# One fp32 copy of x on chip, split anew for each use and turned in place, in a decoder block on eight cores

## The chip, the cores and the metric

The program runs on the 8 cores of one Trainium2 chip. All cores run the same instructions, each for its own 64 of the 512 tokens; there is no exchange between cores. The time is the device time of the slowest core in microseconds.

## The reference

One decoder block for x of 512 tokens by 2048 features, fp32 in and out. Heads are 8 of 128 on each branch.

```
h = RMSNorm(x)
[qA,kA,vA,zA, qB,kB,vB,zB, gA,gB] = h @ W_in          # one projection
yA = MoBA(qA,kA,vA; T5 bias) * silu(zA)               # blocks of 256 keys: own block causal, past one selected
yB = Retention(qB,kB,vB) * silu(zB)                   # rotated q, k, decay by distance, y normed per head
x += (sigmoid(gA) * yA@W_A + sigmoid(gB) * yB@W_B) @ W_o
x += sigmoid(RMSNorm(x) @ W_pg) * (p @ W_pp)
out = RMSNorm(x)
```

## The kernel before

**What each core does.** Keys and values are needed for all tokens, everything else for the core's own 64. Retention keys are computed for all tokens in fp32 precision out of three matmul passes: each operand is split into a high part (rounded to the fp32r format) and a low part (the rest), and `passes` (L805 to L808) multiplies hi by hi, hi by lo, lo by hi. Attention keys and all values are never built. Instead the own queries are folded with the key weights and multiplied with x (`scores_a`), and the probabilities of both branches are first multiplied with x (`ctx`, 16 feature tiles) and only then with the value weights (`val`). So x is used four times: for the keys of the first and of the second half of the retention heads, for the attention scores (all three with features on the partitions), and for the contexts (with tokens on the partitions).

**Stages**, in order of time: keys of the first half (to about 80 us), keys of the second half (97 to 178), fold and scores (to 283), softmax (to 299), contexts and values (to 386), then the projections of the branches, output and gate, with the final norm. Between these stand `own` steps: projections of the own tokens, for which PE holds 64 tokens as the fixed operand and runs a block of weights past it in fp32 (`halves`, L814 to L817).

**The stream.** All weights come in 292 blocks of 512 KB (128 partitions x 1024 fp32), x in 8 more with features on the partitions (`xT`, a chunk of two feature tiles each) and 2 with tokens on the partitions (`xn`, chunks 6 and 7). SP issues all 302 in the order of `QUEUE` (L731 to L743). A block lands in a slot of 4 KB per partition; before the issue SP waits until the slot's former user is done (`slot_empty`, L707). `share_slots` (L351) gives the slots out: a ring of 9, three slots for the high parts of keys weights, and areas that other tiles leave free for a while.

**The plan.** `make_plan` (L161) writes one list of entries by estimated durations and due times; every engine walks through this list and does its own part of each entry, in this order. `split` places a split entry up to four blocks ahead of its use, but never ahead of the keys step, x square or split before it. `job` and `chain` place an entry after a given delay.

**x in the kernel before.** `xT_hi` and `xT_lo` (32 KB per partition each) hold the whole split x. Each `xT` block lands in a ring slot, is scaled by g_mix and split once (ACT L1106, DVE L1299), and both key halves and the scores read the parts. For the contexts x is needed by token, over the same 64 KB: chunks 0 to 5 are turned on PE, hi and lo apart (L973: four 128x128 transposes a round, 24 rounds), and copied back (ACT L1224, DVE L1442); chunks 6 and 7 are loaded again as `xn` and split (L1113, L1305), and get g_mix at the copy out of their context (L1246). Weights of keys are split at L1113 and L1305 too. The 16 x slots come free two at a time behind each pair of context steps (L403).

**Softmax** of the scores runs on DVE and ACT (`soft`, `exp`, `norm`), PE turns the probabilities (L1027) and the parts are made of them. The first context step needs all of it.

Of the kernel before, what the change touches and what calls it, by code (L numbers as in the profile page):

```python
# [7 lines left out]
P = 128  # L8
# [50 lines left out]
RING = 9  # L59
# [3 lines left out]
TURNED = 6  # L63
MIDDLE = 6
XN_AHEAD = 1
X_SLOTS, EXTRA_SLOTS = 16, 4
# [8 lines left out]
BLOCKS = "own", "keys", "fold", "val", "xT", "xn"  # L75
# [85 lines left out]
def make_plan():  # L161
# [6 lines left out]
    for k in range(CHUNKS):  # L168
        plan.split("xT", k)
# [62 lines left out]

    pairs = [(c, half) for c in range(TURNED) for half in range(2)]

    def turn_pair(scored):
        if pairs and pairs[0][0] <= scored:
            c, half = pairs.pop(0)
            step("x_turn", c, 2 * half)
            step("x_turn", c, 2 * half + 1)

    for c in range(CHUNKS):
        fold(2 * c)
        fill(most=2, least=1)
        if c >= MIDDLE:
            turn_pair(c - 2)
        fold(2 * c + 1)
        fill(most=2, least=1)
        fill(most=1)
        fill(least=1)
        if c >= 3:  # L250
            turn_pair(c - 2)
# [70 lines left out]
WEIGHTS = [e for e in STREAM if e[0] not in ("xT", "xn")]  # L322
# [8 lines left out]
RING_SLOT = X_SLOTS  # L331
# [11 lines left out]
GATE_SLOT, PLE_SLOT, Z_SLOT = CTX_SLOT + 2, CTX_SLOT + 4, CTX_SLOT + 5  # L343
# [7 lines left out]
def share_slots():  # L351
# [10 lines left out]
    def give():  # L362
        while queue:
            kind, s = queue[0][:2]
            fits = [place for place in free if place[0] not in until or
                    kind not in ("xT", "xn") and used_at[s] < until[place[0]]]
# [7 lines left out]
    for i, e in enumerate(PLAN):  # L374
        free = [place for place in free if until.get(place[0], i) >= i]
        give()
        if e[0] == "split" and S_OF[e[1:]] not in lands:
# [11 lines left out]
        elif e[0] == "split" and e[1] in ("xT", "xn"):  # L389
            free.append((lands[S_OF[e[1:]]][0], (e[1], e[2])))  # L390
# [11 lines left out]
        elif e[0] == "ctx" and e[1] % 2:  # L402
            free += [(half + e[1] // 2, ("ctx", e[1])) for half in (0, CHUNKS)]  # L403
# [46 lines left out]
def hybrid_block(nc, w_stream, x_t, x_n, x_tok, p_own, cols, g_final, rel_bias, c_onehot, c_mask, c_turn, c_turn_own,  # L450
# [24 lines left out]
    xT_hi, x_at = place("xT_hi", [P, KT, S], F32R)  # L475
    xT_lo, _ = place("xT_lo", [P, KT, S], F32R)
    over_x = overlay(x_at, 64 * KIB)
    xn_hi, xn_lo = over_x("xn_hi", [P, KT, TT, P], F32R), over_x("xn_lo", [P, KT, TT, P], F32R)
# [30 lines left out]
    table, _ = place("table", [P, S])  # L509
# [22 lines left out]
    landing_slots(z_at, 4 * KIB, 1)  # L532
    probs, probs_at = place("probs", [P, S])
    y_row = overlay(probs_at, 2 * KIB)("y_row", [P, CH])
    gap = overlay(probs_at, 2 * KIB)("gap", [P, S])
    inv_x, _ = place("inv_x", [P, S])
# [6 lines left out]
    over_decay = overlay(decay_at, 8 * KIB)  # L543
    junk, g_sb = over_decay("junk", [P, 2, CH]), over_decay("g_sb", [2, 2, CH])
# [34 lines left out]
    with ExitStack() as ctx:  # L579
# [33 lines left out]
        x_turned, xn_hi_ready, xn_lo_ready = sem("x_turned"), sem("xn_hi_ready"), sem("xn_lo_ready")  # L613
# [48 lines left out]

        def unit_done(eng, unit):
# [9 lines left out]
        def parts_of(kind, *rest):  # L673

            if kind == "xT":
                k = rest[0]
                return [t[:, 2 * k:2 * k + 2, :].rearrange("p k n -> p (k n)") for t in (xT_hi, xT_lo)]
            if kind == "xn":
                k = rest[0]
                return [t[:, 2 * k:2 * k + 2, :, :].rearrange("p k t n -> p (k t n)") for t in (xn_hi, xn_lo)]  # L680
# [25 lines left out]
        def _(sp):  # L706
            def slot_empty(former):  # L707
# [7 lines left out]
                elif kind == "ctx":  # L715
                    sp.wait_ge(ctx_done, 2 * (i + 1))
                elif kind == "x_rms":
# [8 lines left out]
                else:  # L726
                    sp.wait_ge(lo_ready, SPLIT_OF[kind, i] + 1)
                    if kind == "xT":
                        sp.wait_ge(x_squared, i + 1)

            for e in QUEUE:  # L731
                kind = e[0]
                if kind in BLOCKS:
# [4 lines left out]
                    elif kind == "xn":  # L738
                        src = x_n[e[2] - TURNED]
# [4 lines left out]
                elif kind == "load":  # L744
# [21 lines left out]
                    elif what == "g_rows":  # L766

                        sp.wait_ge(p_a_turned, TT)
# [35 lines left out]
        def _(pe):  # L804
# [51 lines left out]
            def keys_step(half, k):  # L856
                split_ready("xT", k)
                split_ready("keys", half, k)
                hi, lo = parts_of("keys", half, k)
                for kk in range(2):  # L860
                    for j in range(4):
                        if k == 0 and kk == 0 and half:
# [3 lines left out]
                                    xT_hi[:, 2 * k + kk, :], xT_lo[:, 2 * k + kk, :],  # L866
# [22 lines left out]
            def scores_a_step(c):  # L889
                pe.wait_ge(qk_lo_ready, 2 * (c + 1))  # L890
                if c == 0:
                    key_bank_empty(7)
                for f in range(2):
                    ft = 2 * c + f
                    hi, lo = tiles(qk_hi[:, c % 2, f, :]), tiles(qk_lo[:, c % 2, f, :])
                    for b in range(TT):
                        w = WIDTH[b]

                        mm = passes(moba[b], hi[:, b, :], lo[:, b, :], xT_hi[:, ft, 0:w], xT_lo[:, ft, 0:w],
# [3 lines left out]
            def ctx_step(d):  # L903
                if d == 0:
                    pe.wait_ge(pB_lo_ready, PAIRS)
                    pe.wait_ge(pA_lo_ready, TT)
                    pe.wait_ge(xn_lo_ready, 2 * TURNED)
# [4 lines left out]
                if d < 2 * TURNED:  # L912
                    pe.wait_ge(xn_hi_ready, d + 1)
                    pe.wait_ge(xn_lo_ready, d + 1)
                elif d % 2 == 0:
                    split_ready("xn", d // 2)
                for half, acc in enumerate(context_bank(d)):
                    tiles_seen = TT - 2 * half
                    for kt in range(tiles_seen):
# [5 lines left out]
                        mm = passes(acc[:, 0:2 * n], xn_hi[:, d, kt, :], xn_lo[:, d, kt, :], hi, lo,  # L925
# [24 lines left out]
            for e in PLAN:  # L950
# [13 lines left out]
                elif kind == "x_turn":  # L964
                    c, i = e[1:]
                    ft = 2 * c + i // 2
                    if ft:
                        pe.wait_ge(xn_lo_ready if i % 2 else xn_hi_ready, ft)
# [121 lines left out]
        def _(act):  # L1090
# [3 lines left out]
            for e in PLAN:  # L1094
                kind = e[0]
                if kind == "split":
                    what = e[1:]
                    s = S_OF[what]
                    hi, _ = parts_of(*what)
                    raw_wait(act, s)  # L1100
                    if what[0] == "xT":
                        i = what[1]
                        act.wait_ge(gains_landed, 16)
# [4 lines left out]
                    else:  # L1108
                        if what[0] == "xn":
                            act.wait_ge(scores_a_done, what[1] + 1)  # L1110
                        elif HIGHS[s][1] is not None:
# [32 lines left out]
                elif kind == "unit_out":  # L1144
# [19 lines left out]
                    elif name[:3] == "out":  # L1164
# [3 lines left out]
                        act.activation(junk[:, i, :], x1[:, i, :], ACT.Square, accum_out=x1_ss[:, i:i + 1]).then_inc(x1_squared, 1)  # L1168
# [8 lines left out]
                elif kind == "unit_in":  # L1177
# [15 lines left out]
                    elif name in ("gate0", "gate1a"):  # L1193
# [3 lines left out]
                        act.activation(junk[:, i, cols], x2[:, i, cols], ACT.Square, accum_out=x2_ss[:, n:n + 1]).then_inc(x2_squared, 1)  # L1197
# [23 lines left out]
                elif kind == "x_turn" and e[2] % 2 == 0:  # L1221
# [389 lines left out]
```

## Time and profile before

| | |
|---|---|
| median of 3 runs | 504.08 us (503.6 to 523.44) |
| profiled execution | 504.49 us, span of the slowest core 502.8 us |
| spans of the cores | 500.1 to 502.8 us |
| granted TensorE clock, mean of a core | 0.988 to 0.997 |
| PE busy | 466.3 us (93%) |
| DVE, ACT busy | 119.8 us, 122.4 us (24% each) |
| moved by DMA | 160.64 MB, 320 GB/s over the span |

The span is from the first to the last instruction of core 1, the slowest. The run's own time is 1.7 us longer. Busy matmul time is modelled from starts, and matmuls overlap, so a busy PE is not one at its peak.

### The profile page before, as it was taken

The numbers are of one execution on the slowest core, as the hardware profiler recorded it, in microseconds if no ns is written. First come the engines' busy times: TensorE is split into PE (matmuls) and PEld (weight loads), VectorE is DVE, ScalarE is ACT, GpSimd is POOL, SyncE is SP. The second block draws the span as 40 slices with busy tenths as digits, with TensorE's granted clock in tenths as the row PEclk, the third lists the DMA queues.
The fourth block names the chain that finished last, engine by engine and source line by source line (L and its number), as shares of the span: only waits on it lengthen the run. The fifth ranks groups of instructions, "written<-read, shape, count | busy, mean of one in ns | idle before, by whom it ended". The sixth has DMA issues, their size and how long they took to land.

```text
span 502.8 us, 7222 instructions; the slowest of 8 cores (500.1 to 502.8 us)
## 1 busy us (share of the span) xinstructions
PE 466.3 (93%) x3066; PEld 280.5 (56%) x3066; DVE 119.8 (24%) x197; ACT 122.4 (24%) x211; POOL 18.8 (4%) x19
## 2 busy tenths in 40 slices
PE   0999999999999997999999989999998999998764
PEld 0856573663556555676666638888886333333322
DVE  2636504902201044322122450000101011020012
ACT  4535517212201051212122042222224000011013
POOL 5000000260000000000000000000000000000000
PEclk9999999999999999999999999999999999999997
DMA  8999999999999999999999999999999999999991
GB/s 233 329 328 329 317 343 322 325 336 337 326 311 344 340 307 340 338 332 315 318 338 337 328 317 341 342 306 335 336 341 307 342 340 321 330 319 344 323 307 59
DMA packets 44935, 160.64 MB, mean 320 GB/s; under 512 B 5300, under 2 KB 5558, under 8 KB 44904
## 3 DMA queue, kind: packets, MB, share of 16 engines
q1 hardware_dynamic: 44744, 159.91, 97.0%
q8 instruction: 24, 0.39, 0.3%
q10 hardware_dynamic: 160, 0.28, 0.1%
q14 instruction: 7, 0.06, 0.1%
HBM read 159.63 MB, written 0.54 MB: 319 GB/s over the span
## 4 chain that ended last, share of the span: by engine, by line
PE 77%; DMA 13%; DVE 5%; ACT 3%; issue 2%; SPq 0%; DVEq 0%; ACTq 0%
PE bank L816 28%; PE bank L806 12%; DMA raw<-in_w_stream 12%; PE bank L807 11%; PE bank L808 11%; PE bank L939 6%; PE bank L885 3%; PE bank L973 2%; ACT k_swap L1206 2%; DMA cols_sb<-in_cols 1%; DVE k_rot L1419 1%; DVE k_swap L1416 1%; PE bank L946 1%; PE bank L1010 1%; DVE slot L1305 1%
## 5 line engine op out<-in xcount | busy, mean ns | idle before, releaser
L816 PE MATMUL bank<-raw,h 128*64 128x512 f32 x256 | 117.2, 597 | 0.8 <-ACT t_gb L1160 0.8
L817 PE MATMUL bank<-raw,h 128*64 128x512 f32 x256 | 117.2, 597 | 0.0
L816 PEld LDWEIGHTS bank<-raw,h 128*64 128x64 f32 x256 | 32.2, 137 | 59.7 <-issue 58.0
L806 PE MATMUL bank<-xT_hi,slot 128*128 128x512 f32 x128 | 53.0, 414 | 12.6 <-DVE slot L1305 12.6
L807 PE MATMUL bank<-xT_lo,slot 128*128 128x512 f32 x128 | 50.9, 398 | 0.0
L808 PE MATMUL bank<-xT_hi,slot 128*128 128x512 f32 x128 | 50.6, 395 | 0.0
L816 PE MATMUL bank<-raw,x_f 128*64 128x256 f32 (+1 forms) x96 | 34.4, 483 | 10.3 <-DMA raw<-in_w_stream 10.2
L806 PEld LDWEIGHTS bank<-xT_hi,slot 128*128 128x128 f32 x128 | 24.5, 192 | 28.3 <-issue 23.4
L806 PE MATMUL bank<-weights,xn_hi 128*128 128x512 f32 x96 | 34.9, 363 | 1.0 <-issue 1.0
L817 PE MATMUL bank<-raw,x_f 128*64 128x256 f32 (+1 forms) x96 | 34.5, 484 | 0.0
L807 PE MATMUL bank<-weights,xn_hi 128*128 128x512 f32 x96 | 34.2, 356 | 0.0
L808 PE MATMUL bank<-weights,xn_lo 128*128 128x512 f32 x96 | 34.0, 354 | 0.0
L817 PEld LDWEIGHTS bank<-raw,h 128*64 128x64 f32 x256 | 32.2, 137 | 0.0
L939 PE MATMUL bank<-raw,ctx_sb 128*64 128x128 f32 x512 | 29.7, 274 | 0.0
L816 PEld LDWEIGHTS bank<-raw,x_f 128*64 128x64 f32 x96 | 11.8, 143 | 31.4 <-DMA raw<-in_w_stream 20.7
L939 PEld LDWEIGHTS bank<-raw,ctx_sb 128*64 128x64 f32 x512 | 27.8, 137 | 1.1
L816 PE MATMUL bank<-raw,m_f 128*64 128x512 f32 x64 | 28.1, 594 | 0.0
L817 PE MATMUL bank<-raw,m_f 128*64 128x512 f32 x64 | 28.1, 594 | 0.0
L808 PEld LDWEIGHTS bank<-xT_hi,slot 128*128 128x128 f32 x128 | 24.6, 192 | 5.5
L807 PEld LDWEIGHTS bank<-xT_lo,slot 128*128 128x128 f32 x128 | 24.6, 192 | 4.9 <-issue 0.2
L1243 ACT ACTIVATE ctx_sb<-bank 128x512 f32<-128x512 f32 x24 | 14.4, 599 | 46.8 <-PE bank L808 46.8
L1305 DVE TENSOR_TENSOR slot<-raw,slot 128x1024 fp32r<-128x1024 f32 x16 | 20.7, 1301 | 20.7 <-ACT slot L1113 20.6
(171 smaller groups left out, 597.1 us busy)
## 6 DMA issues: line engine op xcount, KB each, us to landing
raw<-in_w_stream SPq DMA_DIRECT2D x292, 512.0 KB, 17.0
raw<-in_x_t SPq DMA_DIRECT2D x8, 512.0 KB, 11.9
raw<-in_x_n SPq DMA_DIRECT2D x2, 512.0 KB, 19.6
x_row<-in_x_tok SPq DMA_DIRECT2D x1, 512.0 KB, 7.4
turn_sb<-in_c_turn SPq DMA_DIRECT2D x2, 128.0 KB, 16.1
table<-bias_row SPq DMA_DIRECT2D x8, 32.0 KB, 12.9
out<-ple SPq DMA_DIRECT2D x1, 256.0 KB, 2.6
out<-ple ACTq DMA_DIRECT2D x1, 256.0 KB, 2.7
```

The source lines that it names most:

```text
L806: pe.matmul(acc, st_hi, mv_hi, start=first, stop=False)
L807: pe.matmul(acc, st_hi, mv_lo, start=False, stop=False)
L808: return pe.matmul(acc, st_lo, mv_hi, start=False, stop=last)
L816: pe.matmul(acc[0:OWN, :], st, left, start=first, stop=last)
L817: return pe.matmul(acc[OWN:P, :], st, right, start=first, stop=last)
L885: mm = pe.matmul(acc[w * OWN:(w + 1) * OWN, head * OWN:(head + 1) * OWN], part[:, head, w, :], q_a[:, head, :], start=head == 0, stop=head ...
L939: mm = pe.matmul(acc[w * OWN:(w + 1) * OWN, i * P:(i + 1) * P], part[:, head * OWN:(head + 1) * OWN], raw_of(s)[:, head * DH:(head + 1) * ...
L946: mm = pe.transpose(to[:, j * P:(j + 1) * P], row[:, j * P:(j + 1) * P], ident)
L973: mm = pe.transpose(bank[X_BANKS[i % 2]][:, t * P:(t + 1) * P], x[:, t * P:(t + 1) * P], ident)
L1206: act.activation(k_swap[to:to + 64, j, :], key_banks[j][at:at + 64, :], COPY).then_inc(k_swapped, 1)
L1243: act.activation(ctx_sb[:, n % CTX_RING, :, :].rearrange("p w (h b t) -> p (w h) b t", h=NH, b=TT) [:, :, 2 * half:2 * half + 2, :], acc[: ...
L1305: dve.tensor_tensor(lo, raw_of(s), hi.bitcast(F32), ALU.subtract).then_inc(lo_ready, 1)
```

## The change

x lands once, in 8 home slots, and stays there in fp32 (`x_home`, 32 KB per partition). Each use splits the chunk anew into a ring of two pairs of slots (`x_parts`): splits 0 to 7 for the first key half, 8 to 15 for the second, 16 to 23 for the scores (all three scaled by g_mix), 24 to 31 for the contexts (unscaled; g_mix comes at the copy out of every context). A split waits until the use two splits earlier has been read. Each of the 16 feature tiles is turned in one round of four transposes from the raw fp32 and copied back over itself in the home slot: the even tile of a chunk by ACT, the odd one by DVE. Nothing is loaded by token. The ring has 13 slots instead of 9. A home slot goes to the stream when its chunk's context split is done; the last two pairs of parts slots, and the areas of the decay (now free of other uses after the softmax) and the bias table, go to it too. The due times of the mean root of x and of the k sums are 2 us later.

```diff
-RING = 9
+RING = 13
-X_SLOTS, EXTRA_SLOTS = 16, 4
+X_SLOTS, PARTS_RING, EXTRA_SLOTS = 8, 2, 4
     for k in range(CHUNKS):                       # first key half
-        plan.split("xT", k)
+        plan.split("x", k)
-    job(5.0, "x_rms")
+    job(7.0, "x_rms")
     for j in range(4):
-        job(2.0 + 0.1 * j, "k_sum", 0, j)
+        job(4.0 + 0.1 * j, "k_sum", 0, j)
     for k in range(CHUNKS):                       # second key half
+        plan.split("x", CHUNKS + k)
         plan.split("keys", 1, k)
     for c in range(CHUNKS):                       # fold and scores
+        plan.emit("split", "x", 2 * CHUNKS + c)
         fold(2 * c)
...
         if c >= 3:
-            turn_pair(c - 2)
+            x_turn(c - 3)
         if c:
             step("scores_a", c - 1)
-        if c >= 2:
-            turn_pair(c - 1)
+    x_turn(CHUNKS - 3)
     fill(least=1)
-    turn_pair(CHUNKS - 2)
+    x_turn(CHUNKS - 2)
     step("scores_a", CHUNKS - 1)
+    x_turn(CHUNKS - 1)
...
-    while pairs or ("p_a", TT - 1) not in plan.entries:
-        turn_pair(CHUNKS - 1)
-        plan.own_step()
+    plan.emit("split", "x", 3 * CHUNKS)
+    while ("p_a", TT - 1) not in plan.entries:
         plan.own_step()
     for j in range(CHUNKS):                       # contexts
-        if TURNED <= j + XN_AHEAD < CHUNKS:
-            plan.emit("split", "xn", j + XN_AHEAD)
-        if TURNED <= j + XN_AHEAD + 2 < CHUNKS:
-            plan.emit("xn", j + XN_AHEAD + 2)
+        if j + 1 < CHUNKS:
+            plan.emit("split", "x", 3 * CHUNKS + j + 1)
         context(2 * j)
# share_slots
-        elif e[0] == "split" and e[1] in ("xT", "xn"):
-            free.append((lands[S_OF[e[1:]]][0], (e[1], e[2])))
+        elif e[0] == "split" and e[1] == "x" and e[2] >= 3 * CHUNKS:
+            free.append((e[2] - 3 * CHUNKS, ("x", e[2])))
...
-        elif e[0] == "ctx" and e[1] % 2:
-            free += [(half + e[1] // 2, ("ctx", e[1])) for half in (0, CHUNKS)]
+        elif e == ("turn_a", TT - 1):
+            free += [(DECAY_SLOT + i, ("turn_a", TT)) for i in range(3)]
+        elif e[0] == "ctx" and e[1] % 2 and e[1] > KT - 1 - 2 * PARTS_RING:
+            at = PARTS_SLOT + 2 * (e[1] // 2 % PARTS_RING)
+            free += [(at + i, ("ctx", e[1])) for i in range(2)]
# what a split into the ring waits for (ACT)
+        def parts_read(eng, n):
+            stage, i = divmod(n, CHUNKS)
+            if stage < 2:
+                eng.wait_ge(step_done, W_OF["keys", stage, i] + 1)
+            elif stage == 2:
+                eng.wait_ge(scores_a_done, i + 1)
+            else:
+                eng.wait_ge(ctx_done, 4 * (i + 1))
...
+                        if n >= 3 * CHUNKS:
+                            act.wait_ge(even_turned, i + 1)
+                            act.wait_ge(odd_turned, i + 1)
+                        if n >= PARTS_RING:
+                            parts_read(act, n - PARTS_RING)
# SP, the load of the final gains
-                        sp.wait_ge(p_a_turned, TT)
+                        sp.wait_ge(ctx_done, 2 * KT)
# PE, a turn round
-                    x = (xT_lo if i % 2 else xT_hi)[:, ft, :].bitcast(F32)
+                    if i == 0:
+                        pe.wait_ge(lo_ready, SPLIT_OF["x", 2 * CHUNKS + c] + 1)
                     for t in range(TT):
-                        mm = pe.transpose(bank[X_BANKS[i % 2]][:, t * P:(t + 1) * P], x[:, t * P:(t + 1) * P], ident)
+                        mm = pe.transpose(bank[X_BANKS[i]][:, t * P:(t + 1) * P], raw[c][:, i * S + t * P:i * S + (t + 1) * P], ident)
```

## Rows read from the trace of the kernel before

**Rows 1.** The page: busy time and share of each engine, bytes, main queue.

```profile
PE 466.3 (93%) x3066; PEld 280.5 (56%) x3066; DVE 119.8 (24%) x197; ACT 122.4 (24%) x211; POOL 18.8 (4%) x19
q1 hardware_dynamic: 44744, 159.91, 97.0%
```

**Rows 2.** Chain of waits, 478 to 503 us: start us, us, what.

```profile
474.20 20.54 DMA raw<-in_w_stream
...
494.79 0.43 PE bank L816
...
495.92 0.48 ACT t_gb L1173
...
498.95 0.72 ACT ple L1274
```

**Rows 3.** Table by stretch: PE, PEld, DVE, ACT, POOL busy, clock, DMA share, GB/s.

```profile
10.00:490.90 480.90, 460.87 (x3028) 277.44 (x3028) 114.59 (x183) 114.77 (x199) 14.88 (x10) 0.99 1.00 328
60.00:70.00 10.00, 10.00 (x44) 5.57 (x44) 0.00 (x0) 0.00 (x0) 0.00 (x0) 1.00 1.00 352
97.00:180.00 83.00, 81.58 (x362) 44.79 (x364) 15.05 (x23) 11.15 (x20) 11.64 (x8) 1.00 0.99 331
180.00:283.00 103.00, 99.64 (x994) 66.94 (x988) 27.70 (x48) 23.57 (x46) 0.00 (x0) 1.00 1.00 329
300.00:386.00 86.00, 85.89 (x800) 75.38 (x798) 2.51 (x3) 22.71 (x42) 0.00 (x0) 1.00 1.01 330
386.00:450.00 64.00, 62.26 (x285) 21.55 (x286) 8.43 (x13) 5.51 (x12) 0.00 (x0) 0.97 1.00 331
450.00:491.00 41.00, 31.22 (x164) 11.48 (x163) 3.08 (x6) 3.23 (x6) 0.00 (x0) 0.96 0.98 320
```

**Rows 4.** Who waited for whom, 450 to 491 us: total, times, longest.

```profile
PEld bank L816 <- DMA raw<-in_w_stream: 18.4, 16, 1.8
```

**Rows 5.** The stream's issues: all; then issues of 300 to 386, 386 to 450 us.

```profile
L743 SPq DMA_DIRECT2D raw<-in_w_stream x292: 327/553/4432, 1.2 to 474.2; - x146
L743 SPq DMA_DIRECT2D raw<-in_x_t x8: 328/360/990, 0.8 to 40.9; - x8
L743 SPq DMA_DIRECT2D raw<-in_x_n x2: 532/2034/3537, 289.3 to 295.7; - x2
DMA to landing us min/median/max: 3.6/17.0/21.4
...
DMA to landing us min/median/max: 10.6/14.8/19.4
...
DMA to landing us min/median/max: 11.7/19.1/21.4
```

**Rows 6.** The whole chain of waits: pairs of turn rounds, start us, us, what.

```profile
235.71 0.90 PE bank L973 x8
...
245.49 1.02 PE bank L973 x8
250.29 0.90 PE bank L973 x8
...
260.39 1.03 PE bank L973 x8
```

**Rows 7.** Instructions of the splits' lines: duration ns min/median/max, first and last start.

```profile
L1106 ACT ACTIVATE xT_hi<-raw,cols_sb x16: 706/711/725, 7.6 to 55.0; 128x512 fp32r<-128x512 f32 x16
L1299 DVE SCALAR_TENSOR_TENSOR xT_lo<-raw,cols_sb,xT_hi x16: 739/747/1526, 8.5 to 55.9; 128x512 fp32r<-128x512 f32 x16
L1113 ACT ACTIVATE xn_hi<-raw x2: 1048/1048/1048, 350.5 to 361.2; 128x1024 fp32r<-128x1024 f32 x2
L1305 DVE TENSOR_TENSOR xn_lo<-raw,xn_hi x2: 1224/1225/1226, 351.6 to 362.4; 128x1024 fp32r<-128x1024 f32 x2
```

**Rows 8.** Chain of waits, 130 to 180 us: own pieces, a keys step between them.

```profile
138.65 0.42 PE bank L816
139.08 0.42 PE bank L816
139.51 0.43 PE bank L806
145.22 0.57 PE bank L816
```

**Rows 9.** Timeline of DVE, 71 to 104 us; then of PE, one row.

```profile
86.60 1.23 DVE L1305 TENSOR_TENSOR slot<-raw,slot 128x1024 fp32r<-128x1024 f32 x1 [4.33 <-ACT slot L1113]
...
93.33 3.35 DVE L1339 RECIPROCAL inv_x<-inv_x 128x512 f32<-128x512 f32 x1
96.60 3.38 DVE L1305 TENSOR_TENSOR slot<-raw,slot 128x1024 fp32r<-128x1024 f32 x2
...
97.91 0.47 PE L806 MATMUL bank<-xT_hi,slot 128*128 128x512 f32 x1 [1.01 <-DVE slot L1305]
```

**Rows 10.** Timelines of DVE and PE in the softmax, 276 to 303 us.

```profile
283.13 0.69 DVE L1452 TENSOR_TENSOR probs_a<-bank,inv_x 128x512 f32<-128x512 f32 x1 [6.93 <-PE bank L808]
...
288.94 0.75 DVE L1477 SCALAR_TENSOR_TENSOR probs_a<-probs_a,row_inv,inv_x 128x512 f32<-128x512 f32 x1
...
290.90 0.66 PE L1027 MATMUL bank<-eyes,probs_a 128*128 128x128 f32 x4
...
299.68 0.47 PE L806 MATMUL bank<-weights,xn_hi 128*128 128x512 f32 x1 [0.98 <-issue]
```

More of the change, by code:

```diff
@@ L74 @@
 BLOCK_LONG = 1.57
-BLOCKS = "own", "keys", "fold", "val", "xT", "xn"
+BLOCKS = "own", "keys", "fold", "val", "xT"
 LEAD = 8.0
@@ L231, in value, with x_turn @@
             step("val", values.pop(0))
[L233 to L239, printed above, removed]
+    def x_turn(c):
+        step("x_turn", c, 0)
+        step("x_turn", c, 1)
     for c in range(CHUNKS):
+        plan.emit("split", "x", 2 * CHUNKS + c)
         fold(2 * c)
         fill(most=2, least=1)
-        if c >= MIDDLE:
-            turn_pair(c - 2)
         fold(2 * c + 1)
@@ L321 @@
 STREAM = [e for e in PLAN if e[0] in BLOCKS]
-WEIGHTS = [e for e in STREAM if e[0] not in ("xT", "xn")]
+WEIGHTS = [e for e in STREAM if e[0] != "xT"]
 W_OF = {(e[0],) + e[2:]: w for w, e in enumerate(WEIGHTS)}
@@ L364, in give @@
             kind, s = queue[0][:2]
+            if kind == "xT":
+                lands[s] = queue.pop(0)[2], None
+                continue
             fits = [place for place in free if place[0] not in until or
-                    kind not in ("xT", "xn") and used_at[s] < until[place[0]]]
+                    used_at[s] < until[place[0]]]
             if not fits:
@@ L376, in share_slots @@
         give()
-        if e[0] == "split" and S_OF[e[1:]] not in lands:
+        if e[0] == "split" and (S_OF[e[1:]] if e[1] == "keys" else S_OF["xT", e[2] % CHUNKS]) not in lands:
             raise ValueError(f"{e} comes before a slot for its block")
@@ L673, in parts_of @@
         def parts_of(kind, *rest):
[L675 to L680, printed above, removed]
+            if kind == "x":
+                at = PARTS_SLOT + 2 * (rest[0] % PARTS_RING)
+                return slots[at][:, :], slots[at + 1][:, :]
             s = S_OF[(kind,) + rest]
@@ L716, in slot_empty @@
                     sp.wait_ge(ctx_done, 2 * (i + 1))
+                elif kind == "turn_a":
+                    sp.wait_ge(p_a_turned, i)
                 elif kind == "x_rms":
@@ L911, in ctx_step @@
                     pe.wait_ge(ctx_ready, 2 * (d - 1))
[L912 to L916, printed above, removed]
+                if d % 2 == 0:
+                    split_ready("x", 3 * CHUNKS + d // 2)
+                x_hi, x_lo = (tiles(part[:, d % 2 * CH:(d % 2 + 1) * CH]) for part in parts_of("x", 3 * CHUNKS + d // 2))
                 for half, acc in enumerate(context_bank(d)):
@@ L1097, in _ @@
                     what = e[1:]
-                    s = S_OF[what]
                     hi, _ = parts_of(*what)
[L1100 to L1103, printed above, removed]
+                    if what[0] == "x":
+                        n, i = what[1], what[1] % CHUNKS
+                        s = S_OF["xT", i]
+                        if n < CHUNKS:
+                            raw_wait(act, s)
+                            act.wait_ge(gains_landed, 16)
+                        if n >= 3 * CHUNKS:
[3 more added lines that the diff above has]
+                            parts_read(act, n - PARTS_RING)
+                    else:
+                        s = S_OF[what]
+                        raw_wait(act, s)
+                    if what[0] == "x" and n < 3 * CHUNKS:
                         for kk in range(2):
@@ L1108, in _ @@
                     else:
-                        if what[0] == "xn":
-                            act.wait_ge(scores_a_done, what[1] + 1)
-                        elif HIGHS[s][1] is not None:
+                        if what[0] == "keys" and HIGHS[s][1] is not None:
                             act.wait_ge(step_done, HIGHS[s][1][1] + 1)
@@ L1220, in _ @@
                     act.activation(by_block(qk_hi[:, ft // 2 % 2, ft % 2, :]), folded(ft), COPY).then_inc(qk_hi_ready, 1)
-                elif kind == "x_turn" and e[2] % 2 == 0:
-                    ft = 2 * e[1] + e[2] // 2
-                    act.wait_ge(x_turned, 2 * ft + 1)
-                    act.activation(xn_hi[:, ft, :, :], tiles(bank[X_BANKS[0]][:, :]), COPY).then_inc(xn_hi_ready, 1)
+                elif kind == "x_turn" and e[2] == 0:
+                    act.wait_ge(x_turned, 2 * e[1] + 1)
+                    act.activation(raw[e[1]][:, 0:S], bank[X_BANKS[0]][:, :], COPY).then_inc(even_turned, 1)
                 elif kind == "exp":
@@ L1285, in _ @@
                     what = e[1:]
-                    s = S_OF[what]
+                    s = S_OF["xT", what[1] % CHUNKS] if what[0] == "x" else S_OF[what]
                     n = SPLIT_OF[what] + 1
                     hi, lo = parts_of(*what)
-                    raw_wait(dve, s)
-                    if what[0] == "xT":
-                        i = what[1]
-                        dve.wait_ge(gains_landed, 16)
+                    if what[0] == "keys" or what[1] < CHUNKS:
+                        raw_wait(dve, s)
+                    if what[0] == "x" and what[1] < 3 * CHUNKS:
+                        i = what[1] % CHUNKS
+                        if what[1] < CHUNKS:
+                            dve.wait_ge(gains_landed, 16)
                         for kk in range(2):
@@ L1438, in _ @@
                                       by_block(qk_hi[:, ft // 2 % 2, ft % 2, :]).bitcast(F32), ALU.subtract).then_inc(qk_lo_ready, 1)
-                elif kind == "x_turn" and e[2] % 2:
-                    ft = 2 * e[1] + e[2] // 2
-                    dve.wait_ge(x_turned, 2 * ft + 2)
-                    dve.tensor_copy(xn_lo[:, ft, :, :], tiles(bank[X_BANKS[1]][:, :])).then_inc(xn_lo_ready, 1)
+                elif kind == "x_turn" and e[2]:
+                    dve.wait_ge(x_turned, 2 * e[1] + 2)
+                    dve.tensor_copy(raw[e[1]][:, S:2 * S], bank[X_BANKS[1]][:, :]).then_inc(odd_turned, 1)
                 elif kind == "soft":
```

67 lines of the change are left out of this document (32 added, 35 removed).

## The prediction

> **What bounds the kernel now.** Read the per-core spans first: all cores lie within 1% and at one clock, so core 1 speaks for the eight. The page gives PE 93% and the main DMA queue 97.0% of the span [rows 1]; shares alone don't decide between two engines that full. The end of the chain of waits does: the last piece before the closing arithmetic is a weight transfer, issued at 474.20 and landed at 494.75; behind it come that block's matmuls, tanh, norm and store, 8.05 us to the end of the span [rows 2]. In the stretch before it PE stands still 16 times for weights (18.4 us of weight loads waiting on transfers, where PE is busy 31.2 of 41.0 us) [rows 3, 4]. So the end is set by when the last block lands. Is the stream of blocks itself held up earlier, by full slots? The table by stretch says no: from 10.0 to 490.9 us the DMA share is 1.00 and the rate 328 GB/s; it is 330 or 331 in the context stage (300 to 386), where PE has no gap, and in the own-weights stage after it [rows 3]. SP does wait for slots all the time, but it waits with work in flight: from issue to landing a block takes a median of 17.0 us, in the context stage never under 10.6 [rows 5]. At 0.524 MB / 328 GB/s = 1.60 us per block these are 10 and, at the least, 6 blocks under way. The queue never runs dry. The program is one stream of 302 blocks, and PE works in its shadow.
>
> The Trainium skill (Trace Analysis, Identifying the Most-Contended Engine) warns against this reading: DMA occupancy misleads, HBM utilization should be used. HBM Reference, Specifications, gives about 358 GB/s for a core with its neighbour streaming; against that 328 is 92%. The trace here supports the occupancy reading by a row of another kind: the rate does not follow the depth of the queue (below). By the page's rate two blocks would be worth 2.9 us instead of 3.2.
>
> **The change, part by part.**
>
> *Removed: two blocks.* Six of eight chunks were already turned on chip; only chunks 6 and 7 came by token. The stream loses 2 of 302 blocks [rows 5]: 2 x 1.60 = 3.2 us earlier landing of the last block. This is on the path that sets the end: **-3.2 us**.
>
> *Removed: transposes.* Before, 12 feature tiles are turned in hi and lo, 24 rounds of four; after, 16 tiles once, 16 rounds. A pair of rounds on the chain takes 0.90 to 1.03 us [rows 6], so 8 rounds fewer are about -3.9 us on PE. It lies before 283 us, where PE is ahead of nothing that the end waits for: 0 us, and 3.9 us of slack. The evacuations change too: 8 copies fewer over both engines, off the path.
>
> *Added: splits of x.* Before, 8 chunks were split once (ACT 2 x 0.71, DVE 2 x 0.75 us) and two more from the token layout (1.05 and 1.23) [rows 7]. Now there are 24 of the first and 8 of the second. ACT gains 16 x 1.42 + 6 x 1.05 = 29 us, DVE 16 x 1.50 + 6 x 1.23 = 31 us, against 122 and 120 busy of 503 [rows 1]. They are spread over 97 to 386 us, where DVE is busy 15 of 83, 28 of 103 and 2.5 of 86 us [rows 3]. Neither becomes a bound.
>
> *Added: a wait, because the parts ring is two deep.* The split for use n waits until use n-2 is read; on ACT everything stands behind it. In the plan the split of step k never stands ahead of step k-1, so what is queued behind it is consumed by PE after step k-1, while the wait is for k-2. It holds up nothing that PE wants sooner. Latency: from release to the last low part is about 2 x 0.71 + 1.05 on ACT, then 1.23 on DVE = 3.7 us, while the keys step that covers it lasts 5.7 us (139.51 to 145.22) and own steps follow [rows 8]. In the fold stage the cover is a whole round of some 14 us (235.71 to 250.29) [rows 6], in the context stage four value steps and two context steps. Price 0; without that cover, 3.7 us for each keys step.
>
> *Moved: around the turn of the keys (80 to 100 us).* DVE is solid there: the key split 86.6, k sums to 93.4, the reciprocal 3.35 us, then the next split, for which PE waits 1.0 us [rows 9]. Two more x splits add 3.0 us to DVE. The moved due times (k sums 2 us later, the mean root 2 us later) put the reciprocal behind the split of keys step 1 instead of ahead of it, which gives 3.35 back there and lets it stand before step 2. I take 0 to +3 us of PE wait, most likely 2.
>
> *Moved: the softmax start.* After the last scores come a turn round pair on PE (1.0 us), its copies (0.6, 0.7), and x split 24 ahead of the softmax on both queues (1.05 then 1.23). So the first softmax operation comes about 3.6 us after the last scores, where it now starts at once (283.13), and the chain from there to the first context matmul at 299.68 is 16.5 us [rows 10]. PE has own steps for it, yet the first turn of probabilities came only 1.2 us after what it waits for (289.7 to 290.9). I take +2.5 us of PE wait, bounds 0 and +3.6.
>
> *PE in all:* -3.9 + 2 + 2.5 = about +0.6 us, bounds -3.9 and +2.7. PE may be late by 9.8 us before the last stretch has no gap left [rows 3], and by about 10.6 us at any point before the queue could run dry [rows 5]. So all this costs **0**.
>
> *Slots.* The ring grows from 9 to 13, and raw x no longer passes through it. In the context stage one home slot comes free per pair of context steps where two did, but four ring slots, the first home slot, and three of decay and table are there already at its start: 8 + j against 2j for j up to 7, always more. No transfer is issued later than before because of slots. What do more slots bring? At a median of 14.8 us in flight the stream ran at 330 GB/s, at 19.1 us at 331 [rows 3, 5]. So depth buys nothing: 0.
>
> *SP's other waits.* The load of the final gains now waits for the end of the context stage (386 us) instead of the last probability turn (299 us). It stands in the queue behind the blocks of the output stage, which SP reaches after that anyway; 0.
>
> **Sum.** Against the profiled execution: 502.8 - 3.2 = 499.6 us of span; 1.7 us lie around it (504.49 for the run), so 501.3. The median of the runs shown, 504.08, is 0.4 below that run, which gives **500.9 us**, a ratio of 0.994. About 2% is what a measurement of this kernel can tell from no change, so this is "same".
>
> **Rivals.**
>
> *The gain doesn't arrive (about 504).* Something small and new takes the three microseconds: a late x split in the last context steps, or PE delays of over 10 us in sum, just past the slack. For it: PE is busy 85.9 of 86 us in the context stage, so lateness there is caught up only behind it. Against it: the own stage after it consumes blocks from stock at 0.86 us each, two pieces 0.43 us apart [rows 8], where the stream brings one in 1.60. 503 to 507; 9%.
>
> *The ring of two shows on PE (slower).* Place: keys steps 9 to 15 of the second half. If each x split started only when the step before it was over, PE would wait 3.7 us seven times: 26 us. Slack takes 9.8, the removed transposes 3.9; 12 us are left, and with the 3.2 of fewer bytes still hidden under PE the run is at 504 + 12 = 516. It decides from (9.8 + 3.9) / 7 = 2.0 us per step on. Against it: 5.7 us of cover against 3.7, and 11 of every 83 us is all that ACT does there. 3%.
>
> *The deeper ring raises the rate (faster).* If the stream could run throughout at the 352 GB/s of its best 10 us [rows 3], 481 us would become 448 and the run about 471. The Trainium skill (HBM Reference, Specifications) leaves that room with its 358 GB/s. Against it stands the equal rate at 14.8 and 19.1 us in flight. 2%; a small share of it (a microsecond or two in stretches at 0.98 or 0.99) another 6%, 498 to 500.
>
> *The change as told:* 80%. Its own spread is that of undisturbed runs (503.6 to 504.5 before) and of the rate, about +-1 us: 499.6 to 502.2. With the neighbours in, 499.0 to 504.0 leaves out under 2 in 10. Faster by over 2% has 0.02, slower by over 2% 0.04 (the second rival and a tail), within 2% 0.94.
>
> **What would show it.** The page: 1.05 MB less on the main queue, share of the span still about 97%, end of DMA near 488. The chain still ends on a weight transfer, landing at about 491.5, with 8 us behind it. PE busy about 4 us less; ACT and DVE each about 30 us more. In 97 to 180 us no wait of PE for x parts over 1 us. A wait of PE at the first probability turn of 1 to 4 us. Wrong would be: a stretch with the DMA share under 0.95, or no wait for weights in the last 40 us (PE has become the bound), or a rate off 328 GB/s by over 1%.

## Result and profile after

The changed kernel is faster by half a per cent, which at the 2% that counts as a difference here is "same": undisturbed runs took 501.01, 501.05 and 501.76 us against 503.6 to 504.75 before, ratio 0.995 (95% interval 0.9935 to 0.9964). Forecast were 500.9 us and 0.994. On this chip some cores run for a whole execution at a lower granted clock now and then, and the time is some per cent longer; ratios leave such runs out, and the experiments compare the spans of the cores at full clock instead.

The page of the changed kernel: busy time, then the main queue (answers to [rows 1]).

```profile
PE 460.5 (92%) x3034; PEld 275.9 (55%) x3034; DVE 146.2 (29%) x231; ACT 147.2 (29%) x245; POOL 18.7 (4%) x19
DMA packets 44647, 159.59 MB, mean 320 GB/s; under 512 B 5268, under 2 KB 5526, under 8 KB 44616
q1 hardware_dynamic: 44456, 158.86, 97.0%
```

1.05 MB fewer, the queue's share unchanged, PE 5.8 us less, ACT and DVE 25 and 26 us more. The chain of waits of the changed kernel, 476 to 500 us (start us, us, what), ends as before [rows 2], 3.6 us earlier:

```profile
473.22 17.90 DMA raw<-in_w_stream
491.12 0.04 issue
491.16 0.43 PE bank L818
...
492.29 0.48 ACT t_gb L1186
...
495.12 0.72 ACT ple L1286
```

The last block lands at 491.12 instead of 494.75, and 8.0 us lie behind it as before. The table by stretch of the changed kernel (columns as in [rows 3]) has the same even stream up to 450 us, and a thinner end:

```profile
10.00:488.00 478.00, 455.73 (x3002) 273.51 (x3004) 140.65 (x218) 139.31 (x233) 14.24 (x10) 1.00 1.00 328
97.00:180.00 83.00, 82.28 (x366) 44.88 (x366) 27.78 (x37) 20.55 (x35) 11.82 (x8) 1.00 1.00 330
283.00:300.00 17.00, 13.97 (x65) 5.05 (x62) 13.12 (x40) 7.13 (x22) 0.00 (x0) 1.00 1.01 329
300.00:386.00 86.00, 85.15 (x799) 74.80 (x797) 8.36 (x8) 29.77 (x47) 0.00 (x0) 1.00 1.00 331
386.00:450.00 64.00, 63.01 (x299) 22.00 (x298) 8.74 (x15) 4.67 (x12) 0.00 (x0) 1.00 1.00 330
450.00:488.00 38.00, 27.74 (x156) 9.73 (x154) 2.29 (x4) 3.11 (x5) 0.00 (x0) 1.00 0.94 312
```

What did move is the depth of the queue, read as the time from a block's issue to its landing: the longer, the more work is in flight. The issues of 300 to 386 us, issue to landing, against 10.6/14.8/19.4 before [rows 5]:

```profile
L745 SPq DMA_DIRECT2D raw<-in_w_stream x54: 327/1235/4487, 299.0 to 384.8; - x54
DMA to landing us min/median/max: 13.7/19.0/21.0
```

PE's waits, 10 to 450 us: the two places of the prediction where work was moved show up as it said, small.

```profile
PE bank L808 <- DVE slot L1319: 13.0, 3, 11.0
PE bank L1032 <- DVE probs_a L1490: 1.0, 1, 1.0
```

Of the 13.0, 11.0 is the start; 2.0 us are at the turn of the keys, where 1.0 was [rows 9]. At the softmax the last scores end on PE at 279.7 (the turn round at 279.71 follows them), the x split and the copies come first, and the softmax starts 3.4 us later. The timelines of PE and DVE in the changed kernel:

```profile
279.71 1.06 PE L978 MATMUL bank<-eyes,raw 128*128 128x128 f32 x8
...
280.81 0.69 DVE L1455 COPY raw<-bank 128x512 f32<-128x512 f32 x1 [3.99 <-PE bank L978]
281.95 1.23 DVE L1319 TENSOR_TENSOR slot<-raw,slot 128x1024 fp32r<-128x1024 f32 x1 [0.45 <-ACT slot L1126]
283.09 0.68 DVE L1465 TENSOR_TENSOR probs_a<-bank,inv_x 128x512 f32<-128x512 f32 x1
...
289.70 0.66 PE L1032 MATMUL bank<-eyes,probs_a 128*128 128x128 f32 x4 [1.05 <-DVE probs_a L1490]
...
298.48 0.47 PE L808 MATMUL bank<-weights,slot 128*128 128x512 f32 x1 [0.98 <-issue]
```

The contexts begin at 298.48 where they began at 299.68 [rows 10], 1.2 us earlier. Half of that was there from the start (the first matmul came at 11.05 instead of 11.62 us), so the turn rounds saved outweigh both new waits by some 0.6 us on these two cores.

### The profile page after: what moved, and what is told of

The parts are those of the page before. It is cut to its first block, busy times and chain, and to the rows that moved or that the text cites. A ratio compares the mean times of both kernels' runs of the same rounds, so it can differ in the third digit from the quotient of the medians.

```text
span 499.1 us, 7229 instructions; the slowest of 8 cores (497.0 to 499.1 us)
## 1 busy us (share of the span) xinstructions
PE 460.5 (92%) x3034; PEld 275.9 (55%) x3034; DVE 146.2 (29%) x231; ACT 147.2 (29%) x245; POOL 18.7 (4%) x19
## 4 chain that ended last, share of the span: by engine, by line
PE 76%; DMA 12%; DVE 6%; ACT 3%; issue 2%; SPq 0%; DVEq 0%; ACTq 0%
PE bank L818 28%; PE bank L808 12%; PE bank L809 11%; DMA raw<-in_w_stream 11%; PE bank L810 11%; PE bank L944 6%; PE bank L888 2%; PE bank L978 2%; DMA cols_sb<-in_cols 1%; ACT k_swap L1219 1%; DVE slot L1319 1%; PE bank L951 1%; DVE slot L1313 1%; ACT slot L1126 1%; PE bank L1015 1%
## 5 line engine op out<-in xcount | busy, mean ns | idle before, releaser
L818 PE MATMUL bank<-raw,h 128*64 128x512 f32 x256 | 118.8, 603 | 0.8 <-ACT t_ga L1173 0.8
L819 PE MATMUL bank<-raw,h 128*64 128x512 f32 x256 | 118.8, 603 | 0.0
L808 PE MATMUL bank<-slot,slot 128*128 128x512 f32 x128 | 52.4, 409 | 13.0 <-DVE slot L1319 13.0
L809 PE MATMUL bank<-slot,slot 128*128 128x512 f32 x128 | 50.5, 395 | 0.0
L1313 DVE SCALAR_TENSOR_TENSOR slot<-raw,cols_sb,slot 128x512 fp32r<-128x512 f32 x48 | 34.8, 767 | 53.1 <-ACT slot L1121 53.1
L810 PE MATMUL bank<-slot,slot 128*128 128x512 f32 x128 | 50.3, 393 | 0.0
L1319 DVE TENSOR_TENSOR slot<-raw,slot 128x1024 fp32r<-128x1024 f32 x24 | 30.7, 1279 | 60.2 <-ACT slot L1126 59.7
L1121 ACT ACTIVATE slot<-raw,cols_sb 128x512 fp32r<-128x512 f32 x48 | 32.0, 715 | 53.0 <-PE bank L810 46.9
L818 PE MATMUL bank<-raw,x_f 128*64 128x256 f32 (+1 forms) x96 | 33.2, 463 | 10.7 <-DMA raw<-in_w_stream 10.5
L808 PEld LDWEIGHTS bank<-slot,slot 128*128 128x128 f32 x128 | 24.4, 191 | 29.2 <-issue 22.8
L1255 ACT ACTIVATE ctx_sb<-bank,cols_sb 128x512 f32<-128x512 f32 x32 | 22.0, 688 | 55.1 <-PE bank L810 55.1
L808 PE MATMUL bank<-weights,slot 128*128 128x512 f32 x96 | 34.9, 363 | 1.0 <-issue 1.0
L809 PE MATMUL bank<-weights,slot 128*128 128x512 f32 x96 | 34.2, 356 | 0.0
L810 PE MATMUL bank<-weights,slot 128*128 128x512 f32 x96 | 34.0, 354 | 0.0
L819 PE MATMUL bank<-raw,x_f 128*64 128x256 f32 (+1 forms) x96 | 33.4, 464 | 0.0
L818 PEld LDWEIGHTS bank<-raw,x_f 128*64 128x64 f32 x96 | 10.9, 136 | 31.5 <-DMA raw<-in_w_stream 20.9
## 6 DMA issues: line engine op xcount, KB each, us to landing
table<-bias_row SPq DMA_DIRECT2D x8, 32.0 KB, 12.3
```

The lines of the kernel that those rows point to most:

```text
L808: pe.matmul(acc, st_hi, mv_hi, start=first, stop=False)
L809: pe.matmul(acc, st_hi, mv_lo, start=False, stop=False)
L810: return pe.matmul(acc, st_lo, mv_hi, start=False, stop=last)
L818: pe.matmul(acc[0:OWN, :], st, left, start=first, stop=last)
L819: return pe.matmul(acc[OWN:P, :], st, right, start=first, stop=last)
L1121: act.activation(hi[:, part], raw_of(s)[:, part], COPY, scale=gmix_col[:, 2 * i + kk:2 * i + kk + 1]).then_inc(xT_first if kk == 0 else hi ...
```

## The experiments

Three explanations could give the same 3 us: the two blocks fewer (the prediction), the turn rounds saved on PE, the deeper ring. The runs add and take bytes, PE work and slots. They come in three groups, each taken on one chip and close together in time, named here by the kernel before's median in each: 500.9, 498.45 and 505.5 us; "cores against before" is the median span of all cores with a granted clock of 0.985 or more, less that of the kernel before in the same group. The medians of single runs of one kernel lie about 1 us to either side of this value, up to 1.9 us for the kernel before in the group of 498.45. Of the three, the changed kernel itself ran only in the group of 505.5, where it stands at -3.1; the third column is the distance to that, and so goes across groups in the rows of the other two.

| kernel | cores against before, us | against the changed kernel, us | expected, us |
|---|---|---|---|
| changed kernel, again | 502.4 - 505.5 = -3.1 | 0 | 0 |
| 8 blocks more | 510.9 - 500.9 = +10.0 | +13.1 | +12.8 |
| 2 blocks more | 498.75 - 498.45 = +0.3 | +3.4 | +3.2 |
| 8 blocks' bytes fewer | 492.35 - 500.9 = -8.55 | -5.4 | -10 to -11 |
| turn rounds twice | 499.0 - 500.9 = -1.9 | +1.2 | 0 to +0.6 |
| turn rounds four times | 513.2 - 500.9 = +12.3 | +15.4 | +13 |
| ring of 9 | 498.3 - 498.45 = -0.15 | +2.95 | 0 (rival +3) |
| ring of 7 | 503.2 - 505.5 = -2.3 | +0.8 | +6 (first theory 0) |
| before, all chunks turned | 503.25 - 498.45 = +4.8 | | -3.2 (rival +4) |
| x splits serial | 502.7 - 505.5 = -2.8 | +0.3 | +12 to +20 |
| small loads late | 494.95 - 498.45 = -3.5; 502.55 - 505.5 = -2.95 | -0.4; +0.15 | -0.5 to -1.1 |

**The changed kernel again**, unchanged, as the reference in the group of 505.5.

> The changed kernel itself on this chip, beside which the next three are read: 501.2 us; cores at full clock with spans of 497 to 499 us.

Its cores at full clock ran 502.4 us where those of the kernel before ran 505.5: 3.1 us less, in a group whose stream is a little slower (324 to 329 GB/s in the long stretches up to 450 us, against 328 to 331). The same chip had served for the group of 500.9, so what made the stream slower stays open.

**Bytes up.** One more transfer ahead of each of 8 (or 2) blocks:

```diff
-RING = 13
+RING = 12
+    again, _ = place("again", [P, STEP])
             for e in QUEUE:
                 kind = e[0]
+                if kind in BLOCKS and e[1] in [100, 120, 140, 160, 180, 200, 220, 240]:
...
+                    sp.dma_start(again[:, :], w_stream[n]).then_inc(again_landed, 16)
```

> The changed kernel with 8 more blocks of 512 KB in its stream (read into a spare 4 KB per partition, one ahead of every 20th block from the 100th on, used by nobody; the ring has 12 slots instead of 13 for it). Theory, the end is set by the bytes of the stream: 8 x 1.60 = 12.8 us more, 501.2 + 12.8 = 514.0 us, and more PE idle for weights at the end. Rival, the change gained by its fewer turn rounds on PE and the stream has room: 501 to 502 us.

> The changed kernel with its two blocks given back: two blocks of 512 KB more in the stream, used by nobody (ring of 12). Theory: 501.2 + 3.2 = 504.4 us, the whole gain gone although turning, splitting and ring stay changed. Rival (turn rounds or ring): 501.2 us.

With 8 blocks the run took 513.88 us (ratio 1.0185, interval 1.0155 to 1.0214), 514.0 were expected. With two, the cores are back at the kernel before. So a block in this stream costs its 1.6 us, and giving back the two blocks takes the whole gain. The ring is one slot shorter in these runs, but that isn't what took it: with two blocks more a core at full clock (4) still streams at the full rate in the context stage, with at least 12.6 us from issue to landing.

```profile
300.00:386.00 86.00, 85.18 (x797) 74.78 (x795) 8.86 (x8) 29.30 (x47) 0.00 (x0) 1.00 1.00 332
```

PE's weight loads wait for blocks twice as long as in the changed kernel, where it was 20.9 us in 19 waits (waits of the kernel with 8 more, 386 us to the end):

```profile
PEld bank L825 <- DMA raw<-in_w_stream: 42.4, 37, 2.6
```

**Bytes down.**

```diff
+        def half_only(e):
+            return e[0] == "own" and 104 <= e[1] < 160 and UNITS[e[2]][1] == "h" and e[3] % 3 == 0
...
+                    if half_only(e):
+                        sp.dma_start(raw_of(s)[:, 0:CH], src[:, 0:CH]).then_inc(semaphore, 16)
```

> The changed kernel in which 16 blocks of the own projections (from the 104th to the 160th) are loaded to half only and PE uses the loaded half twice, so PE's work is the same and the result of these projections is not: 8 blocks of bytes less. Theory, bytes set the end: up to 12.8 us less, but PE's gap in the last stretch (38.0 - 27.7 = 10.3 us) is used up first, so 490 to 491 us and hardly any wait for weights left. Rival, PE's work sets the end: 501 us.

496.46 us (ratio 0.9839, 0.980 to 0.9878), 4 to 5 less than the changed kernel instead of 10. Two things took the rest. Half a block is not half price: by the packets of the main queue from 150 to 300 us, where the halved blocks lie, on core 2,

```
bytes  packets  mean ns
2048      2048    138.9
4096     10527    197.6
```

so the 2048 halved packets saved 2048 x 58.7 ns / 16 engines = 7.5 us, not 12.8 (133 to 139 ns on the four cores read, so up to 8.5). And the context stage no longer ran at the full rate (table by stretch, then issue to landing in it):

```profile
300.00:386.00 86.00, 85.92 (x798) 75.63 (x800) 8.58 (x7) 28.80 (x44) 0.00 (x0) 1.00 0.97 314
```

```profile
DMA to landing us min/median/max: 5.3/15.8/20.3
```

At 314 instead of 331 GB/s, 86 us carry 4.4 us of stream fewer. This core is the worst: the other seven ran the stage at 317 to 325 GB/s, so that in the median less was lost, which leaves room for the 5.4 us that the cores gained. My expectation had PE's gap in the last stretch as the limit; the limit stood in the context stage, where the stream had got so far ahead that SP waited for slots until only 5.3 us of work were in flight.

**PE's work up.** Each turn round two or four times (`list(range(TT)) * 2` or `* 4` in the loop of transposes).

> The changed kernel with each of the 16 turn rounds run twice on PE (same result): 64 transposes more, 16 x 0.49 = 7.8 us of PE before 283 us, twice what the change took away. Theory: hidden, 501.0 to 501.8 us. Rival, the change gained by the 8 turn rounds it saves: 501.2 + 7.8 = 509 us.

> The same with each round run four times: 192 transposes more, 48 x 0.49 = 23.5 us of PE. Theory: PE's gap of 10.3 us in the last stretch is gone and the rest shows: 501.2 + 13.2 = 514 us, with no wait for weights in the last 40 us. If PE had far more room than I read, 501; if none, 525 us.

Twice: 1.2 us for 7.8 us of work (ratio to before 0.9971, 0.9943 to 0.9998), hardly more than the scatter. So the rival in which 8 saved rounds made the gain is out: by it 16 rounds more should cost 6 to 8 us. Four times: +15.4 us. Both sizes were near what I wrote, the place was not. The table by stretch of the fourfold kernel on a core at full clock:

```profile
283.00:300.00 17.00, 17.00 (x125) 13.49 (x124) 1.39 (x2) 1.20 (x2) 0.00 (x0) 1.00 0.63 200
300.00:386.00 86.00, 83.50 (x696) 65.08 (x695) 22.39 (x47) 30.85 (x54) 0.00 (x0) 1.00 0.95 305
386.00:450.00 64.00, 62.15 (x394) 32.50 (x394) 6.41 (x10) 10.50 (x22) 0.00 (x0) 1.00 0.96 313
```

The stream lost 17 x (1 - 200/330) = 6.7, 6.8 and 3.3 us there, 16.8 in sum. The waits for weights at the end didn't vanish, as I had said they would (PE 5.9 us, its weight loads 11.9 us). A late PE shows in this kernel as a dry queue in the middle, and not as a used-up gap at the end.

**Slots.** `RING = 9` and `RING = 7`, nothing else. The ring of 9 ran in the group of 498.45, the ring of 7 in that of 505.5.

> The changed kernel with a ring of 9 slots as before instead of 13, nothing else. Theory, bytes set the end and the queue stays filled: as the changed kernel, 501.0 to 501.8 us. Rival, the gain came from the deeper ring: back to 504 us.

> The changed kernel with a ring of 7. My first theory (depth buys nothing while the queue holds several blocks): 501 to 502 us. The theory after the ring of 9 ran its context stage at 309 to 316 GB/s: each slot short there costs its block, so with two slots fewer than 9 about 3.2 us more: 507 us, a rate under 305 GB/s from 300 to 386 us, and the time from issue to landing in that stage down to 3 to 4 us at the least.

With the ring of 9 the cores are back at the kernel before (-0.15 us): what the rival said, not what I did. The comparison holds within the group too: the changed kernel with its small loads late, which is no faster than the changed kernel (below), took 494.95 us there, the ring of 9 took 498.3. A core at full clock (0) in the context stage:

```profile
300.00:386.00 86.00, 85.91 (x800) 75.38 (x798) 8.63 (x8) 28.80 (x46) 0.00 (x0) 1.00 0.94 309
```

```profile
DMA to landing us min/median/max: 5.2/11.3/20.8
```

The new design hands the stream one home slot per pair of context steps where the old one gave two; without the four ring slots the queue gets short just there. The ring of 7 then cost less than the ring of 9, 0.8 us and not 6, which is within the scatter: its slowest core ran the context stage at 319 GB/s with 7.6 us of least depth. In that group the stream is slower by itself, and the changed kernel has 15.8 us or more in flight on its cores at full clock instead of 11.2 to 13.7. A slower stream gets less far ahead of PE and needs fewer slots; that fits, but wasn't tested by itself. What four ring slots are worth is therefore only bounded: 3 us in one group, under 1 us in the other.

**The two blocks gone, in the old layout.** The kernel before with chunks 6 and 7 turned too, in the old way. This takes the two blocks out and adds 8 turn rounds, 3.9 us of PE:

```diff
-TURNED = 6
+TURNED = 8
-        "x_n": np.ascontiguousarray(x.reshape(TT, P, KT // 2, 2, P)...[TURNED:]),
```

> The kernel before with one part of the change alone: chunks 6 and 7 are turned on PE too (hi and lo, in the old way), so the two blocks by token are gone; 8 turn rounds more on PE (+3.9 us), ring of 9 and whole split x as before. Theory: 504.0 - 3.2 = 500.8 us, up to 0.7 more since PE is later. Rival, PE's work sets the end: 504.0 + 3.9 = 508 us.

The cores took 4.8 us more than the kernel before in the same group, and its one undisturbed run took 507.55 us: near the rival's time, though not by the rival's path, since the last block still landed 8 us before the end (493.47 of 501.4 us on core 4). Two blocks fewer and 8 rounds more made it slower, where 16 rounds more had cost the changed kernel 1.2 us. Table by stretch and issue to landing, core 4 at full clock:

```profile
300.00:386.00 86.00, 85.25 (x786) 74.93 (x788) 0.29 (x1) 19.49 (x34) 0.00 (x0) 1.00 0.91 300
```

```profile
DMA to landing us min/median/max: 4.0/6.9/9.2
```

The arithmetic closes roughly. The stream arrives 3.2 us earlier, PE 3.9 us later, and of the 10.6 us that lay in the queue at the least [rows 5] 3.5 should be left; 4.0 are. At 300 to 305 GB/s, the range of the four cores at full clock, instead of 330 the stage loses 6.5 to 7.8 us; less 3.2 for the bytes that is +3.3 to +4.6, and the cores show +4.8. Which part of it is due to PE's 3.9 us and which to the full slots wasn't taken apart.

**The ring of two made serial.**

```diff
+                        if CHUNKS < n < 2 * CHUNKS:
+                            parts_read(act, n - 1)
-                        if n >= PARTS_RING:
+                        elif n >= PARTS_RING:
```

> The changed kernel in which the x split of each second-half keys step but the first waits until the step just before has been read (instead of the one before that): the rival in which the ring of two shows on PE, made real. By its price PE waits 7 x 3.7 = 26 us between 97 and 210 us. By my first theory 9.8 + 3.9 us of that are absorbed, 516 us less the 3.2 of bytes if these still count, 513. By the theory that PE's room is what lies in the queue in the context stage (13.7 us at the least from issue to landing, of which some 8 can be spent): 501.2 + 26 - 6 to 10 = 517 to 521 us.

It costs 0.3 us, nothing beyond the scatter. PE is busy 77.5 instead of 82.3 us from 97 to 180, and its waits for the parts sum to 5 us, not 26, nearly all of it in one place (core 6, 97 to 300 us):

```profile
PE bank L808 <- DVE slot L1321: 5.0, 3, 4.6
```

The chain of waits shows that one whole, ahead of a keys step that has two own pieces between it and the one before:

```profile
105.00 0.73 ACT slot L1123
105.76 1.58 DVE slot L1315 x2
107.45 0.66 issue
108.11 2.29 DVE slot L1321
110.53 0.77 PE bank L808
```

Later splits cost PE almost nothing: between two keys steps lie longer own steps ([rows 8]: own pieces up to 139.51), which cover them. My price of that rival forgot them. So the ring of two was a rival with no bite, and both theories' times for it were wrong.

**The start.** Four small loads and the bias row's job moved two x blocks later (`if k == 3` for the load, `if k == 4` for the job).

> The changed kernel with four small loads (bias table inputs and own p) issued behind the fourth x block instead of the second, and the bias row's work two steps later. In the changed kernel's first 10 us the rate falls to 96, 272 and 262 GB/s in the three microseconds from 5 to 8, against 328 in the steady stream: (232 + 56 + 66) / 328 = 1.1 us of stream. Theory: what the stream gains at its start comes off the end, 0.5 to 1.1 us less, 500.2 to 500.8 us. Rival, the start doesn't matter because PE sets its own pace: 501.2 us.

> The changed kernel with the four small loads behind the fourth x block, again, now beside the changed kernel on the same chip: 0.5 to 1.1 us less than that if the stream's start counts, none if PE sets the pace.

Beside the changed kernel in one group: 502.55 against 502.4 us, no gain. In the changed kernel the share of the DMA engines is 0.96 to 1.02 in the stretches of two microseconds from 4 to 10 us, at 198 to 272 GB/s: the engines are busy and move little. Small packets that cost the same time wherever they are sent would fit that and the missing gain; no run shows them by themselves. I had read the GB/s and not the share.

## Why the prediction was right, and where its working was not

*Bytes, -3.2 us on the path:* held, in this layout. Last landing 3.6 us earlier, span 3.7 shorter, two blocks more take it all back, eight cost 13.

*Turn rounds, 0 on the path:* held as to the time. PE's busy sum fell by 5.8 us, more than the 3.9 counted along the chain: the records of the turn rounds sum to 14.9 us before and 8.7 after, and the records of a pair overlap.

*Splits:* ACT +25 and DVE +26 us, where 29 and 31 were counted without the copies that fall away; neither became a bound. PE's waits show none for the two-deep ring.

*Turn of the keys and softmax:* +1.0 us (2 taken) and +1.0 us (2.5 taken), inside their bounds; the softmax started 3.4 us after the last scores (3.6 said). PE at the contexts' start was 1.2 us early instead of 0.6 late in all.

*A sign of being wrong that came:* a stretch with the DMA share under 0.95. From 450 to 488 us it is 0.94 at 312 GB/s on core 3, and 0.92 to 0.98 on the eight cores. It doesn't tell the two kernels apart: in the kernel before the share from 450 to 491 us is 0.98 on core 1, but 0.93 to 0.98 over the cores. The last section has what fits it.

*The step that failed:* "So depth buys nothing: 0", and with it the room of "about 10.6 us at any point before the queue could run dry". I took equal rates at medians of 14.8 and 19.1 us for proof that depth doesn't matter, but both lie on the flat part. That the stream and not PE sets the end is shown by the price of the added blocks, not by those two rates. Read across the kernels, by the least time from issue to landing in the context stage, over the cores at full clock of the profiled execution:

| kernel | least issue to landing, us | GB/s, 300 to 386 us |
|---|---|---|
| 8 blocks more | 17.6 to 18.1 | 328 to 331 |
| changed, again (slower stream) | 15.8 to 17.6 | 325 to 329 |
| 2 blocks more | 12.0 to 13.0 | 330 to 332 |
| changed | 11.2 to 13.7 | 328 to 331 |
| x splits serial (slower stream) | 9.1 to 11.3 | 322 to 329 |
| before | 8.6 to 10.7 | 328 to 331 |
| small loads late | 6.7 to 10.7 | 329 to 331 |
| turn rounds twice | 5.1 to 8.3 | 321 to 334 |
| ring of 7 (slower stream) | 4.8 to 7.6 | 314 to 324 |
| 8 blocks' bytes fewer | 4.9 to 5.8 | 314 to 325 |
| ring of 9 | 4.2 to 5.2 | 309 to 321 |
| all turned, old way | 3.4 to 5.7 | 300 to 305 |
| turn rounds four times | 3.3 to 4.3 | 299 to 305 |

The loss begins somewhere between 8 and 6 us: a core with 8.3 us ran at 323 GB/s, one with 6.7 still at 329. So the kernel before stood some 1 to 5 us from the edge, not 10.6. Fewer bytes move the stream towards it (it gets ahead of PE and fills the slots); in the old layout, with 3.9 us more of PE, the outcome was a loss of 4.8 us. The gain of 3.2 us is that of the bytes. In the group of 498.45 it came through only with the added slots, since the ring of 9 lost all of it; in the group of 505.5 most of it was there with a ring of 7. In the profiled executions PE was 1.2 us earlier at the contexts' start, the ring four slots (6.4 us) longer, and the least depth rose from 10.6 to 13.7 us although the stream was 3.2 us ahead. So the forecast of the time was in part luck: the slots were there, but were given no value.

The rival "the gain doesn't arrive" (9%) came nearest to this, with a wrong cause: I had looked for small delays of PE, not for slots. The rival of a faster rate through depth is out: the rate stayed at 328.

## What to carry to other kernels

When a transfer stream sets the end, a removed block is worth its time only if slots and the consumer let the rest move up; read the shortest time from issue to landing in the consumer's busiest stage, and compare it before and after, since that, and not the DMA share while it is still 1.00, says how near the other bound is. Take bytes, consumer work and slots apart in experiments: an edit that harms by itself (turning the last two chunks in the old layout cost 4.8 us) can be part of a gain when slots and less consumer work come with it. A gap at the end of an engine's timeline is no store that can be spent in the middle: the fourfold turn rounds lost 17 us of stream there while PE still waited for weights at the end.

## What the hardware showed beyond that

A block is spread over 16 DMA engines, and these don't finish together. The landing records of the last block, first and last of its 16 parts:

```
kernel    issue    first part   last part
before    474.2    488.7        494.7
changed   473.2    482.7        491.1
```

The last part sets the landing. Between first and last lie 8.4 us here and 6.0 before, but over the eight cores 5.0 to 8.4 and 5.3 to 6.5, so this is no clear effect of the change. An engine that is done early finds no further block, which fits the DMA share under 1 in the last stretch of both kernels. Which engine is the last, and why, stays open.

The same spread fits the place of the edge. In the context stage of the kernel before the parts of a block land 5.3 to 7.5 us apart (medians of the eight cores), and the rate falls once the least time to the landing of the last part is about that short: by this reading the quick engines have then run out of work before the slow ones. In the kernel with all chunks turned in the old way the parts land only 2.0 to 2.5 us apart on the cores at full clock, as if the quick engines had lost their lead. No run tested this by itself.

A 2 KB packet took 139 ns and a 4 KB packet 198 ns in the kernel with halved blocks, so halving the row of a transfer saved three tenths of its time.
